# Hybrid decoder step on eight cores: six orders of work rearranged, first query projection taken from unnormalised inputs, squares of one norm summed on TensorE

### Which function is being tuned?

```python
def rmsnorm(x, g):
    x32 = x.astype(jnp.float32)
    y = x32 * lax.rsqrt(jnp.mean(x32 * x32, axis=-1, keepdims=True) + RMS_EPS)
    return (y * g.astype(jnp.float32)).astype(x.dtype)
...
def mixer_ab(h, prm, j, kv_bufs, h0):
    z = h @ prm['w_in_ab'][j]
    qkv = z[..., :QKV_A].reshape(n, t, N_DIL, 3, H_A, HEAD_DIM)
    u = z[..., QKV_A:]
...
    out_a = (num / den[..., None]).reshape(n, t, D_A)
    y, h_last = s5_scan(u, ...)
    zb = jax.nn.gelu(y)
    out_b = zb * jax.nn.sigmoid(zb @ prm['w_glu'][j].astype(jnp.float32) + prm['b_glu'][j].astype(jnp.float32))
    mix = jnp.concatenate([out_a, out_b], axis=-1).astype(h.dtype) @ prm['w_out_ab'][j]
...
def trunk(x, p, caches, prm):
    for i in range(DEPTH):
        h = rmsnorm(x, prm['g_pre_mix'][i])
...
        x = x + rmsnorm(mix, prm['g_post_mix'][i])
        hf = rmsnorm(x, prm['g_pre_ffn'][i])
        f = jnp.square(jax.nn.relu(hf @ prm['w_ff1'][i])) @ prm['w_ff2'][i]
        x = x + rmsnorm(f, prm['g_post_ffn'][i])
        gate = jax.nn.sigmoid(rmsnorm(x, prm['g_ple'][i]) @ prm['w_ple_gate'][i])
        x = x + (p[i] @ prm['w_ple'][i]) * gate
```

### What does the change do?

- The start: the first weight loads no longer wait for the first half of `xw` but for the fourth of eight warm-up products. The first query unit (`q0`) multiplies `x` times gain, made by VectorE, and the inverse root is applied when VectorE takes it from PSUM. The squares of the last four of eight tiles are added in two pairs ahead of the mean; 8 products of `keep_busy` go. The products of `q1` and `q2` run in halves of the depth.
- Values of the second dilation (`v1`) and the S5 state: one unit rather than two is made with whole inputs ahead of the split ones, and VectorE makes low parts before the final state of S5.
- Scores among the `v2` units are softened in smaller steps at other places.
- End of the first mixer: the mask of the samples' scores is loaded early into room of its own; three S5 outputs, then the samples' transposes, then the fourth; the samples' weighed values (`so`) run through the four groups of 32 output rows in turn for each block of keys, rather than through all ten blocks for each group; their transpose comes after the first GLU unit, and the splits of the first output weights go ahead.
- Norms: the mean of `ffn` is taken after 9 units of `up` rather than 6, its squares are added two units later, that of `ple` after 4 units of `gate` rather than 5. `keep_busy` ahead of `up` goes (10), ahead of `gate` it is 5 rather than 10.
- Second layer's mixer: queries come first, keys after, with new orders on three engines; the eight tiles of squares of the norm `pre1` go to TensorE each, in turn with the queries' products, and VectorE adds none of them.

```diff
           + [(f"up0.{b}", 1) for b in range(16)] + [(f"down0.{m}", 2) for m in range(8)]
-          + [("ple0b", 1)] + [(f"gate0.{b}", 1) for b in range(4)] + [("kvc", 2), ("qca", 2), ("qcb", 2)]
+          + [("ple0b", 1)] + [(f"gate0.{b}", 1) for b in range(4)] + [("qca", 2), ("kvc", 2), ("qcb", 2)]
           + [(f"out1.{b}", 1) for b in range(4)] + [("ple1a", 1)]
           + [(f"up1.{b}", 1) for b in range(16)] + [(f"down1.{m}", 2) for m in range(8)]
...
 LOWS_IN_SCAN = ({2: 5, 5: 6}, {1: 14, 4: 15})
 
-V1_WHOLE = 2
+V1_WHOLE = 1
 
 LAG = 2
 
-MS_AT, MS_PLE_AT = 6, (5, 5)
-
-LAST_APART = ("post0", "postffn0", "pre1", "post1", "postffn1")
+MS_AT, SUM_AT, MS_PLE_AT = 9, 5, (4, 4)
+
+LAST_APART = ("post0", "postffn0", "post1", "postffn1")
 N_BANKS = 8
 
 
 
-ORDER_C = """kc0 kc1 kc2 kc3 qc0 qc1 qc2 sc0 sc1 qc3 sc2 sc3 qc4 tc0 tc1 qc5 sc4 sc5 qc6 qc7 tc2 tc3 vt0 vt1 scc sc6 sc7
-oc0 oc1 tc4 tc5 oc2 stc tc6 tc7 soc sotc oc3"""
-TAKEN_C = """ex0 ex1 ex2 ex3 tc0 tc1 ex4 ex5 tc2 tc3 vt0 vt1 exs oc0 oc1 ex6 tc4 tc5 ex7 oc2 stc tc6 tc7 soc oc3"""
-SOFTENED_C = """kc0 kc1 kc2 kc3 qc0 qc1 qc2 ms0 ms1 qc3 nm0 nm1 ms2 ms3 qc4 nm2 nm3 qc5 ms4 ms5 qc6 qc7 nm4 nm5 mss ms6 ms7 nms nm6 nm7"""
+ORDER_C = """qc0 qc1 qc2 qc3 kc0 kc1 sc0 sc1 sc2 sc3 kc2 qc4 qc5 tc0 tc1 sc4 sc5 tc2 tc3 qc6 qc7 sc6 sc7 kc3 scc
+tc4 tc5 vt0 vt1 oc0 oc1 stc tc6 tc7 oc2 soc sotc oc3"""
+TAKEN_C = """ex0 ex1 ex2 ex3 tc0 tc1 tc2 tc3 ex4 ex5 ex6 ex7 tc4 tc5 vt0 vt1 exs oc0 oc1 stc tc6 tc7 oc2 soc oc3"""
+SOFTENED_C = """qc0 qc1 qc2 qc3 kc0 kc1 ms0 ms1 nm0 ms2 nm1 ms3 nm2 kc2 qc4 nm3 qc5 ms4 ms5 nm4 qc6 nm5 qc7 ms6 ms7 nm6 kc3 nm7 mss nms"""
 ORDER_C, TAKEN_C, SOFTENED_C = ([(x[:-1], int(x[-1])) if x[-1].isdigit() else (x,) for x in order.split()] for order in (ORDER_C, TAKEN_C, SOFTENED_C))
 
...
-    units += [("y", r) for r in range(4)]
-    units += [("st", n) for n in range(3)] + [("yt", r) for r in range(4)] + [("so",), ("sot",)]
-    units += [("glu", m) for m in range(4)]
+    units += [("y", r) for r in range(3)] + [("st", n) for n in range(3)] + [("y", 3)] + [("yt", r) for r in range(4)]
+    units += [("so",), ("glu", 0), ("sot",)] + [("glu", m) for m in range(1, 4)]
     for layer in range(2):
         if layer == 1:
-            units += ORDER_C[:2] + [("ms", "pre1")] + ORDER_C[2:]
+            units += ORDER_C[:4] + [("ms", "pre1")] + ORDER_C[4:]
         units += [("out", layer, m) for m in range(8)]
         units += [("ple", layer, 0), ("ms", f"post{layer}")] + [("ple", layer, m) for m in range(1, 4)]
         units += [("up", layer, n) for n in range(MS_AT)] + [("ms", f"ffn{layer}")] + [("up", layer, n) for n in range(MS_AT, FF_TILES)]
...
+        XW, XG0 = tiles(xw[:, :], KC), tiles(region_ut[:, 2048:2048 + KC * NW], KC)
         G = param[:, 0:80].rearrange("p (l k c) -> p l k c", l=2, k=5)
         H = tiles(region_h[:, :], KC)
...
-            sp.wait_ge(xw_in[0], 16)
+            sp.wait_ge(paced, 1)
 
             def s5_tables(b):
...
             pool.dma_start(MASK_A, a["mask_a"]).then_inc(mask_in, 16)
+            pool.dma_start(MASK_SA, a["mask_sa"][:, 0:PAST2_AT]).then_inc(ms_in, 16)
+            pool.dma_start(MASK_PAST2, a["mask_sa"][:, PAST2_AT:SSA]).then_inc(ms_in, 16)
             pool.wait_ge(kv_taken.sem, kv_taken.at(("v1b", 1)))
             for h in range(2):
...
             pool.wait_ge(made.sem, made.at(("o", 7)))
-            pool.dma_start(MASK_SA, a["mask_sa"]).then_inc(ms_in, 16)
             pool.dma_start(region_ca[:, :], a["v_seen"]).then_inc(vs_in, 16)
...
 
             pe.wait_ge(warm_made, 1)
-            for _ in range(8):
-                pe.matmul(begin("ms", "w")[:, 0:256], H[:, 0, 0:P], H[:, 0, 0:256], start=True, stop=True)
+            for n in range(8):
+                mm = pe.matmul(begin("ms", "w")[:, 0:256], H[:, 0, 0:P], H[:, 0, 0:256], start=True, stop=True)
+                if n == 3:
+                    mm.then_inc(paced, 1)
             pe.wait_ge(const_in, 16)
-            mean_square(("ms", "w"), [SQ0[:, k, :] for k in range(KC)], lambda k: (sq0_made.sem, sq0_made.at(("w", k // 4))))
-            keep_busy(("q", 0, 0), 8)
+            mean_square(("ms", "w"), [SQ0[:, k, :] for k in range(6)], lambda k: (sq0_made.sem, sq0_made.at(("w", 0))) if k < 4 else (wsum_made, 1))
             outs = [begin("q", 0, m)[:, 0:NW] for m in range(4)]
             for half, h in enumerate(HALF_AT["q0"]):
                 pe.wait_ge(*loaded(h))
                 W = tiles(ring[:, (h % RING) * HALF:(h % RING + 1) * HALF], 4)
                 for k in range(4 * half, 4 * half + 4):
-                    pe.wait_ge(h_made.sem, h_made.at(("w", k)))
+                    pe.wait_ge(xg0_made.sem, xg0_made.at(k))
                     for m in range(4):
...
-                        mm = pe.matmul(outs[m], W[:, k % 4, cols_of(m)], H[:, k, CONTEXT:], start=k == 0, stop=k == KC - 1)
+                        mm = pe.matmul(outs[m], W[:, k % 4, cols_of(m)], XG0[:, k, :], start=k == 0, stop=k == KC - 1)
                         if k == KC - 1:
                             mm.then_inc(made.by(("q", 0, m)), 1)
-            chunk_ms("c0")
 
             def early_parts(name):
...
                 WH, WL = early_parts(f"q{g}")
                 outs = [begin("q", g, m)[:, 0:NW] for m in range(4)]
-                for m in range(4):
-                    for k in range(KC):
-                        if m == 0:
-                            pe.wait_ge(w_hi.sem, w_hi.at(HALF_AT[f"q{g}"][k // 4]))
-                            pe.wait_ge(xq_lo.sem, xq_lo.at(k))
-                        pe.matmul(outs[m], WH[k][:, cols_of(m)], XQH[:, k, :], start=k == 0, stop=False)
-                        pe.matmul(outs[m], WH[k][:, cols_of(m)], XQL[:, k, :], start=False, stop=False)
+                for half in range(2):
+                    for m in range(4):
+                        for k in range(4 * half, 4 * half + 4):
+                            if m == 0:
+                                pe.wait_ge(w_hi.sem, w_hi.at(HALF_AT[f"q{g}"][half]))
+                                pe.wait_ge(xq_lo.sem, xq_lo.at(k))
+                            pe.matmul(outs[m], WH[k][:, cols_of(m)], XQH[:, k, :], start=k == 0, stop=False)
+                            pe.matmul(outs[m], WH[k][:, cols_of(m)], XQL[:, k, :], start=False, stop=False)
...
 
             pe.wait_ge(hp_made, 1)
-            for r in range(4):
+            def s5_output(r):
+
...
                 mm.then_inc(made.by(("y", r)), 1)
 
+            for r in range(3):
+                s5_output(r)
             pe.wait_ge(ss_norm, 1)
             for n, blocks in enumerate(((PAST1_AT, 4), (PAST2_AT, 4))):
                 out = begin("st", n)
...
             pe.transpose(out[:, 0:P], SS[:, 0:P], ident[:, :])
             pe.transpose(out[0:96, P:2 * P], SS[:, NEW_AT:PAST1_AT], ident[:, :]).then_inc(made.by(("st", 2)), 1)
+            s5_output(3)
             for r in range(4):
                 pe.wait_ge(y_taken.sem, y_taken.at(r))
                 out = begin("yt", r)
@@ -1155,18 +1170,21 @@
             pe.wait_ge(vn_taken.sem, vn_taken.all)
             pe.wait_ge(vs_in, 16)
             out = begin("so")
-            for j in range(4):
-                rows, cols = slice(32 * j, 32 * j + 32), slice(j * P, (j + 1) * P)
-                for b in range(9):
-                    pe.matmul(out[rows, 0:P], PTS[:, b, rows], V_SEEN[:, b, cols], start=b == 0, stop=False)
-                mm = pe.matmul(out[rows, 0:P], PTS[0:96, 9, rows], VN[0:96, cols], start=False, stop=True)
+            for b in range(10):
+                for j in range(4):
+                    rows, cols = slice(32 * j, 32 * j + 32), slice(j * P, (j + 1) * P)
+                    if b < 9:
+                        pe.matmul(out[rows, 0:P], PTS[:, b, rows], V_SEEN[:, b, cols], start=b == 0, stop=False)
+                    else:
+                        mm = pe.matmul(out[rows, 0:P], PTS[0:96, 9, rows], VN[0:96, cols], start=False, stop=True)
             mm.then_inc(made.by(("so",)), 1)
-            pe.wait_ge(so_taken, 1)
-            out = begin("sot")
-            pe.transpose(out[:, 0:P], so, ident[:, :]).then_inc(made.by(("sot",)), 1)
 
             W = projection("glu")
             for m in range(4):
+                if m == 1:
+                    pe.wait_ge(so_taken, 1)
+                    out = begin("sot")
+                    pe.transpose(out[:, 0:P], so, ident[:, :]).then_inc(made.by(("sot",)), 1)
                 out = begin("glu", m)
                 gemm(out[:, 0:NW], W, [ZB[:, k, :] for k in range(4)], cols_of(m),
...
+                    for m in range(4):
+                        mm = pe.matmul(outs[m], W[k][:, cols_of(m)], own_x[k], start=k == 0, stop=k == KC - 1)
                         if k == KC - 1:
-                            mm.then_inc(made.by(("kc", m)), 1)
-                norm_ms("pre1", NW)
-                for kind, *at in ORDER_C[2:-1]:
+                            mm.then_inc(made.by(("qc", m)), 1)
```

(162 more changed lines are left out.)

34 lines of the change are left out of this document (11 added, 23 removed).

### Where does the old version spend its time?

How to read it: one execution, slowest core, us unless ns; L and a number is a source line. 1 busy time by engine, 2 the same in 40 slices (tenths; PEclk the granted TensorE clock), 3 DMA queues, 4 the chain that set the end, 5 groups by cost and what they waited for, 6 DMA issues and landing times.

```text
span 935.0 us, 18049 instructions; the slowest of 8 cores (926.0 to 935.0 us)
## 1 busy us (share of the span) xinstructions
PE 878.0 (94%) x6710; PEld 780.8 (84%) x6710; DVE 495.5 (53%) x873; ACT 384.9 (41%) x741; POOL 51.1 (5%) x93
## 2 busy tenths in 40 slices
PE   8899999999999798997988999999999878999997
PEld 6776875986898575686978999999998768999997
DVE  3799869796422646720577666544385542210005
ACT  3734533424434354635745555433256244110004
POOL 1000000011012203000000000000011010000000
PEclk9899999999999899998998999999999999999999
DMA  7842051204113217727343555555435425788883
GB/s 225 269 181 81 11 197 19 91 1 145 68 58 137 86 57 176 133 81 241 104 146 136 170 178 177 183 179 181 156 121 196 181 102 204 254 287 277 286 272 113
DMA packets 32883, 143.96 MB, mean 154 GB/s; under 512 B 4020, under 2 KB 16700, under 8 KB 18596
## 3 DMA queue, kind: packets, MB, share of 16 engines
q1 hardware_dynamic: 29056, 123.28, 39.7%
q0 software_dynamic: 3456, 19.36, 6.1%
q10 hardware_dynamic: 288, 0.18, 0.1%
HBM read 137.63 MB, written 12.37 MB: 160 GB/s over the span
## 4 chain that ended last, share of the span: by engine, by line
PE 73%; DVE 11%; issue 7%; DMA 4%; ACT 4%; SPq 1%; DVEq 0%; POOL 0%; ACTq 0%; POOLq 0%
PE psum L1341 8%; PE psum L1368 6%; PE psum L795 5%; PE psum L802 4%; PE psum L1361 3%; PE psum L1357 3%; PE psum L1356 3%; PE psum L1295 3%; PE psum L1296 3%; PE psum L1298 3%; DMA ring<-in_wall 3%; PE psum L905 2%; PE psum L909 2%; PE psum L902 2%; PE psum L1019 2%
## 5 line engine op out<-in xcount | busy, mean ns | idle before, releaser
L2167 DVE TENSOR_TENSOR ring_lo<-ring,w_hi_ring 128x2048 fp32r<-128x2048 f32 x38 | 86.8, 2291 | 66.5 <-ACT w_hi_ring L1482 66.3
L1482 ACT ACTIVATE w_hi_ring<-ring 128x2048 fp32r<-128x2048 f32 x38 | 72.4, 1910 | 21.1 <-DMA ring<-in_wall 21.1
L1341 PE MATMUL psum<-region_bm,ring 128*128 128x136 f32 x640 | 76.5, 283 | 3.9 <-ACT region_bm L1746 3.9
L1341 PEld LDWEIGHTS psum<-region_bm,ring 128*128 128x128 f32 x640 | 76.0, 193 | 4.2 <-issue 4.2
L1295 PE MATMUL psum<-x_parts,w_hi_ring 128*128 128x264 f32 x288 | 73.9, 291 | 0.0
L1296 PE MATMUL psum<-x_parts,ring_lo 128*128 128x264 f32 x288 | 73.2, 288 | 0.0
L1356 PE MATMUL psum<-hid_parts,w_hi_ring 128*128 128x264 f32 x256 | 63.0, 285 | 0.0
L1357 PE MATMUL psum<-hid_parts,ring_lo 128*128 128x264 f32 x256 | 63.0, 284 | 0.0
L1368 PE MATMUL psum<-region_h,ring 128*128 128x136 f32 x512 | 59.5, 279 | 0.0
L1368 PEld LDWEIGHTS psum<-region_h,ring 128*128 128x128 f32 x512 | 59.4, 190 | 0.0
L1296 PEld LDWEIGHTS psum<-x_parts,ring_lo 128*128 128x128 f32 x288 | 55.5, 193 | 0.1
(11 more groups left out here) (489 smaller groups left out, 1979.9 us busy)
## 6 DMA issues: line engine op xcount, KB each, us to landing
ring<-in_wall SPq DMA_DIRECT2D x107, 1024.0 KB, 5.8
out_kept_a<-in_cache_a POOLq DMA_DIRECT2D x1, 4064.0 KB, 12.5
region_h<-in_xT SPq DMA_DIRECT2D x3, 1024.0 KB, 22.3
s_ca<-region_ca POOLq DMA_DIRECT2D x1, 2304.0 KB, 9.4
region_h<-in_kt_seen POOLq DMA_DIRECT2D x1, 2304.0 KB, 13.6
region_ca<-in_v_seen POOLq DMA_DIRECT2D x1, 2304.0 KB, 15.4
ring<-s_k SPq DMA_DIRECT2D x16, 128.0 KB, 5.5
ring<-s_ca SPq DMA_DIRECT2D x4, 512.0 KB, 12.0
```

Of the source, the lines that this page charges most:

```text
L1341: mm = pe.matmul(outs[m][:, 0:OWN], W[m][:, k, cols_of(m % 2)], X[:, k, 0:OWN], start=k == 0, stop=k == KC - 1)
L1482: act.activation(high_part(h), ring[:, (h % RING) * HALF:(h % RING + 1) * HALF], ACT.Copy).then_inc(w_hi.by(h), 1)
L2167: dve.tensor_tensor(W_LO[:, h % RING], whole, high_part(h).bitcast(F32), ALU.subtract).then_inc(w_lo.by(h), 1)
```

### How fast was the old version?

| | before |
|---|---|
| time, median of 2 runs | 937.19 us (935.64 to 938.73) |
| time of the profiled execution | 936.68 us |
| its span, slowest core (core 1) | 935.0 us (cores: 926.0 to 935.0) |
| PE busy | 878.0 us, 94% |
| PEld busy | 780.8 us, 84% |
| DVE busy | 495.5 us, 53% |
| ACT busy | 384.9 us, 41% |
| POOL busy | 51.1 us, 5% |
| mean granted TensorE clock, median of the two dies | 0.980, 0.979 |
| share of PE in the chain that ended last | 73% |
| share of DVE, ACT, DMA, "issue" in it | 11%, 4%, 4%, 7% |

### What was predicted before the run?

TensorE was taken to bound the kernel, busy for 94% of the span; gains of about 19 us, less about 1 us for new waits, gave 919 us, with 929 to 936 us if gaps merely move.

### Did it help?

Run time stayed within half a per cent, down by 0.45%.

| | before | after |
|---|---|---|
| time, median | 936.60 us (23 runs) | 932.73 us (24 runs) |
| ratio, 95% interval | | 0.9955, 0.9937 to 0.9973 |
| profiled execution, its span | 936.68 us, 935.0 us | 928.76 us, 927.2 us |
| spans of its cores | 926.0 to 935.0 us | 897.3 to 927.2 us |

The gain is real and small, and the time lies above the forecast 919 us, within the 929 to 936 us that the forecast named for its other side. The ratio compares executions in which both dies took about equally long; in the changed kernel each of these, too, holds the slower kind of cores that the next paragraphs describe.

A forecast was written before the change was run, and what follows sets the result against it.

The forecast's parts named there:

- other side: Whole kernel: gaps merely move, VectorE and ScalarE pace stages, PE runs more at low clock; 8 us or nothing gained, 929-936 us.
- The step that failed: the start: Start: issuing weights some 4 us earlier fills the hole before they land at about 32 us; about 3 us gained.
- all new waits: Whole kernel: about 1 us lost in new waits, taken off the summed gain of about 19 us.
- The samples' weighed values: End of first mixer: groups of output rows in turn gain about 5 us, plus 1 us for GLU and splits behind.
- The wait of 5.4 us for low parts: `v1` stage: PE waits for low parts of values; VectorE makes them before the final state, about 4 us gained.
- The post norm and the idle products ahead of `up`: First post norm's 4.3 us wait loses a VectorE split, about 2 us; idle products ahead of `up` and `gate`, about 2 us.
- The mean of `ffn`: Norm of `ffn`: the wait of 2.8 us for its mean goes.
- The second mixer: Second layer's mixer: squares add about 1.5 us of products, reordered softmax work closes some gaps; net gain 1 us.

### Why the forecast of 919 us was wrong

**The main cause.** The changed kernel is 25 us faster on a core that keeps its clock, and gives 18 to 20 us back because, in nearly every execution, at least one pair of neighbouring cores (0 and 1, 2 and 3, and so on) is granted only 0.81 of full clock for some 160 us, from about 68 to 228 us: a fallen pair, its mean clock under 0.97 where others have 0.98 to 0.99. The program ends with its slowest core. One line of the new start brings this: the first weight loads wait for a warm-up product rather than for the core's own input. With that line alone put back, the changed kernel took 913.5 us (ratio 0.9748, 0.9721 to 0.9775) with no fallen pair among 20, against 932.3 us with 8 of 24 for the changed kernel on the same chip. With that line alone added to the kernel before, 11 of 14 executions had a fallen pair, median 953.6 us, against two of 17 and 937.9 us without it. Three of the 11 and both of the two were of a deeper kind, 991 to 1036 us; leaving these out, it is eight against none. The line is not the only way to a fall: on another chip the kernel before had fallen pairs in five of seven executions.

**How the line does it.** Before, the two cores of a pair got their input 0.7 to 2.0 us one behind the other, and waiting for it kept them apart: in the profiled execution they began the products of the first layer's first keys, at about 60 us, 2.5 to 3.8 us apart. A signal from TensorE's warm-up comes at the same moment everywhere (loads at 5.15 to 5.5 us in all cores), and pairs can run in step. Of 32 pairs in eight traces, of both kernels and of edits of them, six of the seven that began these products within 0.6 us of each other fell, none of the 25 that were 0.86 us or more apart. Two things speak against taking this for the whole mechanism: one of the six fell at 17 us, long before these products, and with the line alone added the one traced execution had its pairs 1.1 to 2.5 us apart. That the line brings the fall is shown by putting it in and taking it out. That being in step is the link is what the 32 pairs agree with; it stays argued: no run set the distance directly, and the times of two cores are each counted from the core's own first instruction. By these times the falls of partners begin and end 0.2 us apart in all six fallen pairs; if they really fall together, the distances are off by as much.

**How deep and how wide it falls.** In the changed kernel cores 2 and 3 stood at 0.81 between 70 and 225 us while cores 0 and 1 of the same die, busy for all of the first 80 us of it as well, stood at 1.00. With the loads again waiting for each core's input no core fell, though all four cores of each die ran the same products. In "TensorE: Matmul & The Clock Gate", section "Seeing it yourself", the Trainium skill tells of a peak-current limiter that takes a whole die to 13/16 of the clock, 1.95 GHz, once a third core of it runs dense matmuls. The level agrees with the trace, 0.81; the extent doesn't. By that rule both kernels would have been slow throughout; here the measurement decides. That a current limit is behind the 0.81 is not shown by any run here.

**The step that failed: the start.** The forecast took 3 us of gain from the earlier weights. The size agrees with that line by itself: where no pair fell, adding it to the kernel before gave 0.997 (0.9947 to 0.9994), about 2.8 us. What failed was to take it as a change within one core. The wait that it removed was also what held neighbouring cores apart, and all eight cores share one time. In place of 3 us gained the fallen pairs cost 18 to 20 us.

**The rest of the new start cost time, where the forecast had it as free.** The forecast put all new waits together at 1 us. With weights 2.1 us earlier, VectorE still began to normalise the next chunk (`c0`) 1.65 us later (38.06 against 36.41 us); its mean now stands behind the first pass of the second query projection (`q1`) in TensorE's order. TensorE was idle for nearly 7 us between 40 and 50 us, where it had been busy throughout, and the key products began at 65.4 us in a core that kept its clock, where the slowest core before began them at 62.8 us. The start put back as a whole gave 0.9686 of the time before (0.9663 to 0.9709), 909.2 us, the loads alone put back 0.9748 (0.9721 to 0.9775), 913.5 us, on another chip; the other parts of the new start thus cost about 4 to 6 us. The runs did not take these parts one by one.

**The later terms were right in kind and too small in sum.** The forecast's own terms add up to 20.8 us, not to about 19; its time would have been 917 us. Behind the start it had 17.8 us of them, less 1 us for new waits; 28.2 us were measured on a core with full clock. The gains below are read from where stages begin in two traces, and no run took these parts one by one.

- The samples' weighed values in turn over four groups of output rows: 6 us forecast with what follows, 7.6 us gained. The 72 recorded products fell from about 10 us to 2.17 us, where each still takes 0.27 us: products of different groups overlap. Some 2 us of this is clock: before, the first half ran at 0.50, 20 products in 4.03 us, the rest at 1.00, 17 in 1.83 us, so that all would have taken about 8 us at full clock (an estimate from that pace). The forecast took eight products of 512 columns in 1.07 us, with the groups in turn, for a third of what 128 columns would give in proportion; that holds for the later pace, and by the 20 in 4.03 us that it names they are a sixth.
- The wait of 5.4 us for low parts (what is left of a value when its high part is taken off): 4 us forecast, 5.1 us gained, but not for the reason given. The forecast put it down to the final S5 state ahead of `v1`. The wait stood at the products of `v2`, the values of the third dilation, where VectorE made new values and softened scores between two sets of low parts; with new places for both it is 0.3 us. Up to the first products of `k2`, the stretch in which the orders around `v1` were changed, only 1.3 us were gained.
- The post norm and the idle products ahead of `up`: 4 us forecast, 5.0 us gained up to the low parts of `up`, although `gate` is in the 4 us. The mean of `ffn`: 2.8 us forecast, 3.2 us gained.
- The early mask and the S5 output moved behind the transposes: not in the sum, 3.0 us gained.
- The second mixer: 1 us forecast. From the start of the first layer's `down` to the mixer's end, a stretch that also holds `gate`, 1.3 us were lost. There the output projection now waits 2.4 us for its weights, where no such wait stood before, so that a faster mixer meets the transfers. 3.6 us were then gained in the rest of the second layer, for which the forecast had nothing.

**The other side that was named** had 929 to 936 us, from gaps that merely move and from more products at the low clock where idle ones are taken out. The time is there, but by luck: moved gaps and fewer idle products did not hold the later stages back, as 909.2 us with the start put back shows, and the low clock came with the loads in step. Idle products put into the start left 3 fallen pairs of 24, on a chip where the changed kernel itself was not run beside them; they filled about half of the idle time. Whether idle time ahead of the key products makes a fall likelier is open.

### What carries over to other kernels?

Before removing a wait at the start of a program on all cores, see whether its moment differs from core to core; it may be what keeps neighbours apart. In the result, read spans and granted clock of every core first: two kinds of cores, one 18 to 20 us longer at 0.81 for a long stretch, say that the work got faster and the clock slower, and no sum of waits on one core can show it. Where products fill only 32 output columns of the array, let the groups take turns (10 us to 2.2 us here, about 2 us of it clock).

### What was not expected of the hardware?

- A granted clock of 0.81 that lasts: from about 68 to 228 us in both cores of a pair, with TensorE 100% busy. It begins 3.5 to 5 us behind the first key products in five of the six fallen pairs seen in a trace. The sixth, in the kernel before with the new start, was at 0.81 from 17 to 177 us.
- It has one length: 158.5 to 160.1 us in each of these twelve cores, whether it began at 17 or at 68 us, with partners within 0.1 us of each other. Where it ended at 177 us, TensorE stayed busy throughout (5.00 of 5.00 us from 175 to 180 us).
- It is a matter of the pair: in the profiled executions partners always fell together, and the other pair of the die could stay at 1.00.
- It exists without the change: on one chip five of seven executions of the kernel before had a fallen pair, on another two of 17. What makes chips differ was not tried, nor why cores 0 and 1 fell in only one of 26 executions of the changed kernel where cores 2 and 3 fell in 19.
- It costs less than its clock: 160 us at 0.81 are 30 us less of full clock, and the core was 19.5 us late. Waits shrink in it (between 150 and 225 us PE stood idle for 3.9 us in core 5, not at all in core 3); the rest was not taken apart.
